# Zero matmuls in TensorE's waits, a moved VectorE split and two new GpSimd waits in a sparse-attention and retention layer

## The chip, the cores and the metric

The kernel runs on the 8 cores of one Trainium2 chip. Each core computes the 128 output rows of its own block of the sequence and shares nothing with the others but the memory. The time is that of the slowest core, in microseconds (us) on the device; the time before is 520.66 us, the median of 3 runs (520.12 to 521.8). The engines are named as the profile names them: PE (TensorE), DVE (VectorE), ACT (ScalarE), POOL (GpSimd) and SP (which issues the weight loads).

## The reference

One decoder layer on x (1 x 1024 x 1024, fp32). The input is normed and projected once; two mixers read that projection:

```
h = rmsnorm(x, g);  z = h @ w_in                       # q_a, kv_a, gates, q_r, k_r, v_r, g_r, m
A: 16 heads, 2 kv heads, width 64: softmax over compressed keys, over selected blocks
   and over a window of 512, summed with sigmoid gates
   compressed keys: gelu((32 rows + positions) @ w1) @ w2, one each 16 rows
B: retention, 4 heads, key 128, value 256, chunks of 128; layer-normed, times silu(g_r)
mix = (sigmoid(m_a) * (A @ w_a) + sigmoid(m_b) * (B @ w_b)) @ w_out
x = x + rmsnorm(mix);  f = (silu(h2 @ w_gate) * (h2 @ w_up)) @ w_down, h2 = rmsnorm(x)
x = x + rmsnorm(f)
```

The kernel computes each fp32 product in three matmuls (high by high, low by high, high by low part), so that every weight block of 128 x 2048 is loaded, rounded by ACT (or DVE) into a high part and subtracted by DVE (or POOL) into a low part before PE can use it.

## The kernel before, in words

Each engine runs one list of instructions in written order, and the lists meet in semaphores only. There are four stages.

Stage 1 goes over the 8 chunks of 128 tokens (the core's own chunk is the last, and earlier cores see zeros). `first_chunks_pe` multiplies chunks 0 and 1 by the four first weight blocks in parts (k-tiles 0 and 1, 2 and 3, 4 to 7), as these parts arrive: the block `B_KR` is loaded and split in two halves (`first_hi`, `first_lo`, then `block_hi`, `block_lo`), and k-tiles 4 to 7 wait for the second block. `x_gain_pool` on POOL applies the gain to the turned input (`x_gain`), `x_hi_act` and `x_lo_dve` split it (`x_lo` counts). Then POOL waits for the rope tables, rotates the keys, and `state_pe` sums the retention state per chunk while DVE adds it up.

Stage 2 projects the core's own rows (queries, gates, retention values), turns keys with `turn_pe`, computes the compressed keys in `mlp_pe` and the retention output. In `stage2_dve` the block `B_VR` (values of retention head 0) is split after `turned_cmp_dve` for `T_KC1` and `T_VC1`, the second halves of the inputs of the compressed keys and values. `stage2_pool` rotates the first half of the queries, issues two DMAs that wait for those two copies, rotates the retention queries, rotates the second half of the queries, then issues eight small DMAs (padding rows, second copies of the keys) and splits the attention values. `state_split_dve(1)` gives the low parts of the summed state for head 1 (`gs_lo` reaches 2), which `state_values_pe(1)` waits for. At the end DVE sets `q1`, works out the gates in place with `L1055` (add one), `L1057` (reciprocal) and `L1059` (times valid), and writes the low parts of the compressed keys and values (`L1064`, `L1066`; `cmp_lo` reaches 2). `first_scores_pe` waits for these before the first attention scores (`L1190`).

Stage 3 is the attention: 64 steps, software pipelined over the heads, with matmuls of other projections ("fillers": blocks `B_FILL` and on) between them. The low parts of the first fillers are made by `split_pool` (`L305`) at the start of `stage3_pool`, with `weigh_pool` for heads 0 and 1 between them; later ones in halves (`L312`).

Stage 4 projects the attention output, merges the branches, turns rows (`turn_rows`, `L1479`) and runs the FFN over 33 weight blocks. After the output projection PE waits for `h_row` (DVE's first half of the normed row), turns it, waits for the split turned rows (`rows_act(4)`, `rows_dve(4)`), projects, and then does the second half (`turn_rows(5)`, `rows_dve(5)`). SP loads a weight block when the block before it in its slot has been multiplied.

Of the kernel before, what the change touches and what calls it, by code (L numbers as in the profile page):

```python
# [13 lines left out]
F32 = mybir.dt.float32  # L14
# [5 lines left out]
P = 128  # L20
# [74 lines left out]
def layer(nc, xt_d, x_d, w_d, const_d, rope_d, pad_d, gain_d, out_d):  # L95
    with ExitStack() as ctx:
# [22 lines left out]
        bst, mv, lnv = tile(ctx, "ret_bn", [RH, 6]), tile(ctx, "ret_mean_var", [RH, 2]), tile(ctx, "ret_ln", [3, RH])  # L119
        ps = ctx.enter_context(nc.psum_tensor("ps", [P, 8, HALF], F32))  # L120
        ident = const[:, C_ID:C_ID + P]


        scb = ExitStack()
# [254 lines left out]

        def first_chunks_pe(pe):  # L380

            for b, bank, done in ((B_KR, 3, kr_done), (B_KV, 0, kv_done)):
                for k0, k1 in ((0, 2), (2, 4), (4, KC)):
                    for c in range(2):
                        if b == B_KR and k0 != 2:
                            pe.wait_ge(x_lo, c + 1 if k0 == 0 else x_n(c))
                        mm = project_pe(pe, ps[:, bank + c, :], *x_of(c), b, HALF, 4, k0, k1, wait=c == 0, count=False)
                        if k1 == KC:
                            mm.then_inc(done, 1)
# [217 lines left out]
        def x_gain_pool(pool, c, first=False):  # L607
# [5 lines left out]
            g = const[:, C_GT + k.start:C_GT + k.stop].unsqueeze(2).to_broadcast([P, k.stop - k.start, P])  # L613
            nc.gpsimd.tensor_tensor(xt[:, c % 2, k], xt[:, c % 2, k], g, ALU.mult).then_inc(x_gain, 1)

        def stage1_pool(pool):
            pool.wait_ge(gains_loaded, 16)
            for first in (True, False):
                for c in range(2):
                    x_gain_pool(pool, c, first)  # L620
            pool.wait_ge(rope_loaded, 16)

            def values_roped(c):
                pool.wait_ge(kv_out, c + 1)
                pool.wait_ge(kr_roped, max(c, 2))
                rope_pool(pool, rows[:, c, :], rt[:, 0:2 * P], rope[:, c, 0:96], 4, 32, kv_roped)
                pool.wait_ge(kv_roped, c + 1)

            def keys_roped(c):
                pool.wait_ge(kr_out, RH * (c + 1))  # L630
                rope_pool(pool, key_rows(c), rt[:], rope[:, c, 96:288], RH, 64, kr_roped)

            keys_roped(0)
            pool.wait_ge(kr_roped, 1)
            x_gain_pool(pool, 2)
            keys_roped(1)
            values_roped(0)
            values_roped(1)
            for c in range(2, CH):
                if c < OWN:  # L640
                    x_gain_pool(pool, c + 1)
                values_roped(c)
                if c >= WIN0:
                    pool.wait_ge(kw_out, c - WIN0 + 1)
                    rope_pool(pool, wrows[:, 0, c - WIN0, :], rt[:, 0:P], rope[:, c, 0:96], 2, 32, kw_roped)
                    pool.wait_ge(kw_roped, c - WIN0 + 1)
                keys_roped(c)
# [350 lines left out]
        def stage2_dve(dve):  # L998
# [14 lines left out]
            turned_keys_dve(dve, T_KS1)  # L1013
            dve.wait_ge(kr_roped, CH)
            nc.vector.tensor_scalar(qscale[:], const[:, C_DQ:C_DQ + RH], rs_own, None, ALU.mult).then_inc(q_scale, 1)
            turned_cmp_dve(dve, T_KC1)
            turned_cmp_dve(dve, T_VC1)
            split_dve(dve, B_VR)
            nc.vector.tensor_copy(maskr[:, 0:P], const[:, C_MASK + P:C_MASK + 2 * P]).then_inc(c2_set, 1)
            nc.vector.tensor_copy(maskr[:, P:2 * P], const[:, C_MASK:C_MASK + P]).then_inc(c2_set, 1)  # L1020
            nc.vector.tensor_copy(maskr[:, 2 * P:], const[:, C_MASK + 2 * P:C_MASK + N_MASK]).then_inc(c2_set, 1)
# [79 lines left out]
        def stage2_pool(pool):  # L1101
            pool.wait_ge(qa_out, 1)
            rope_pool(pool, qrow[:, 0:HALF], qt[:], const[:, C_ROPEA:C_ROPEA + 96], 8, 32, q_roped)

            for t, (i, x) in enumerate(((T_KC1, kcs), (T_VC1, vcs))):
                pool.wait_ge(t_act, i + 1)
                pool.wait_ge(t_dve, i + 1)
                pool.wait_ge(cmp_pos, t + 1)
                pool.dma_start(x[64:128, :, 0:15 * CPITCH], x[0:64, :, CPITCH:16 * CPITCH]).then_inc(cmp_up[t], 16)

            pool.wait_ge(q_roped, 1)
            pool.wait_ge(qr_out, RH)
            rope_pool(pool, qrr[:], qt[:], const[:, C_ROPER:C_ROPER + 192], RH, 64, qr_roped)
            pool.wait_ge(qr_roped, 1)
            pool.wait_ge(qa_out, 2)
            rope_pool(pool, qrow[:, HALF:D], qt[:], const[:, C_ROPEA:C_ROPEA + 96], 8, 32, q_roped)

            pool.wait_ge(pads_set, 2)
            for v in range(KV):
                pool.dma_start(klo[64:65, v, :], pad_d).then_inc(pads_loaded, 16)  # L1120
                pool.dma_start(klw[64:65, v, 0:NWIN * P], pad_d[:, WIN0 * P:S]).then_inc(pads_loaded, 16)

            pool.wait_ge(t_act, T_KW1 + 1)
            for v in range(KV):
                there, here = slice(64 * (1 - v), 64 * (1 - v) + 64), slice(64 * v, 64 * v + 64)
                for x in (kk, kkw):
                    w = S if x is kk else NWIN * P
                    pool.dma_start(x[there, v, 0:w], x[here, v, 0:w]).then_inc(keys_twice, 16)

            for n, (x, v) in enumerate(((vs[:], vS), (wrows[:, 1], vW))):  # L1130
                x = x.rearrange("p c (v d) -> p c v d", v=KV)
                nc.gpsimd.tensor_copy(v[:, :, :, 0:DH], x).then_inc(v_hi, 1)
                pool.wait_ge(v_hi, n + 1)
                nc.gpsimd.tensor_tensor(v[:, :, :, DH:P], x, v[:, :, :, 0:DH].bitcast(F32), ALU.subtract).then_inc(v_lo, 1)
# [279 lines left out]
            done.then_inc(att_p, 1)  # L1414

        def stage3_pool(pool):
            split_pool(pool, B_FILL + 1)
            for p in range(2):
                split_pool(pool, B_FILL + 2 + p)
                weigh_pool(pool, p)  # L1420
            for s in range(STEPS):
                if s % 4 == 1 and s // 4 + 4 < HEADS:
                    query_pool(pool, s // 4 + 4)
                if s % 8 == 3 and s >= 8:
                    pair_add(pool, nc.gpsimd, s // 8 - 1)
                if s % 4 == 3 and s + 6 < STEPS:
                    weigh_pool(pool, next_part(s - 1)[0])
                if s % 8 == 6 and s >= 8:
                    pair_lo(pool, nc.gpsimd, s // 8 - 1)
                if s == NORM_AT + RH:  # L1430
                    norm_pool(pool)
                for b in SPLIT_AT:
                    if s in (SPLIT_AT[b], SPLIT_AT[b] + 1):
                        half_split_pool(pool, b, s - SPLIT_AT[b])
# [120 lines left out]
        def stage4_pe(pe):  # L1555
            def turn_rows(i, done, src):
                pe.wait_ge(done, i % 2 + 1)
                rows_pe(pe, i, src)
# [13 lines left out]
            mix_whole_pe(pe, B_WO + 1, 7)  # L1572
            rows_project_pe(pe, "mix", B_WO + 2, 6, 1)
            rows_project_pe(pe, "mix", B_WO + 3, 7, 1)
            turn_rows(4, h_row, h2)
            rows_project_pe(pe, "h", B_FFN, gate_up_bank(0), 0)
            turn_rows(5, h_row, h2)
            rows_project_pe(pe, "h", B_FFN + 1, gate_up_bank(1), 0)
# [343 lines left out]
```

## Time and profile before

| what | value |
|---|---|
| median of the runs | 520.66 us |
| the profiled execution | 515.09 us |
| span of its slowest core (core 1) | 513.3 us |
| spans of the 8 cores | 506.8 to 513.3 us |
| PE, DVE, ACT, POOL busy | 90%, 73%, 58%, 48% |
| chain that ended last | PE 56%, DVE 20%, DMA 9%, ACT 8% |
| weight DMA in the last quarter | about 340 GB/s |

The profiled execution took 1.8 us more than the span of its slowest core, and 5.6 us less than the median. The granted clock in the profile is 1.00 where TensorE runs at 2.4 GHz and 0.50 where it runs at 1.2 GHz.

### The profile page before, as it was taken

The numbers are of one execution on the slowest core, as the hardware profiler recorded it, in microseconds if no ns is written. First come the engines' busy times: TensorE is split into PE (matmuls) and PEld (weight loads), VectorE is DVE, ScalarE is ACT, GpSimd is POOL, SyncE is SP. The second block draws the span as 40 slices with busy tenths as digits, with TensorE's granted clock in tenths as the row PEclk, the third lists the DMA queues.
The fourth block names the chain that finished last, engine by engine and source line by source line (L and its number), as shares of the span: only waits on it lengthen the run. The fifth ranks groups of instructions, "written<-read, shape, count | busy, mean of one in ns | idle before, by whom it ended". The sixth has DMA issues, their size and how long they took to land.

```text
span 513.3 us, 6771 instructions; the slowest of 8 cores (506.8 to 513.3 us)
## 1 busy us (share of the span) xinstructions
PE 463.9 (90%) x2461; PEld 388.5 (76%) x2461; DVE 372.8 (73%) x531; ACT 296.6 (58%) x477; POOL 243.8 (48%) x223
## 2 busy tenths in 40 slices
PE   0898999999999978949987899999889799999995
PEld 0686888888887878948866778888676477888873
DVE  1559639437419988885878977878856799987885
ACT  2655343342335664836894486777485759676773
POOL 2259735625614384676296897868782400000000
PEclk9999999999999999979998999999899999999999
DMA  7965121021042899523422332344479999999971
GB/s 164 335 245 203 67 82 66 18 83 41 1 179 93 271 290 327 149 83 95 151 82 84 110 137 82 121 154 161 154 233 284 337 344 335 343 350 339 342 275 41
DMA packets 15473, 93.08 MB, mean 181 GB/s; under 512 B 2000, under 2 KB 2128, under 8 KB 5968
## 3 DMA queue, kind: packets, MB, share of 16 engines
q1 hardware_dynamic: 14256, 88.67, 50.6%
q0 software_dynamic: 1184, 3.98, 3.0%
q8 instruction: 20, 0.33, 0.3%
q14 instruction: 13, 0.11, 0.1%
HBM read 90.25 MB, written 0.52 MB: 177 GB/s over the span
## 4 chain that ended last, share of the span: by engine, by line
PE 56%; DVE 20%; DMA 9%; ACT 8%; issue 4%; SPq 2%; POOL 1%; DVEq 0%; ACTq 0%; POOLq 0%
PE ps L329 15%; PE ps L331 15%; PE ps L330 15%; DVE w_lo_ring L325 4%; DMA rope_tables<-rope 4%; PE ps L1232 3%; DMA w_raw_last<-weights 3%; PE ps L1214 2%; DMA w_raw_ring<-weights 2%; DVE w_hi_ring L294 2%; DVE neg_max L1388 2%; ACT w_hi_ring L282 1%; DVE probs_T_lo_even L1292 1%; PE ps L1193 1%; PE ps L1521 1%
## 5 line engine op out<-in xcount | busy, mean ns | idle before, releaser
L325 DVE TENSOR_TENSOR w_lo_ring<-w_raw_ring,w_hi_ring 128x2048 fp32r<-128x2048 f32 (+1 forms) x35 | 81.1, 2331 | 13.9 <-ACT w_hi_ring L282 13.8
L282 ACT ACTIVATE w_hi_ring<-w_raw_ring 128x2048 fp32r<-128x2048 f32 (+1 forms) x38 | 71.0, 1878 | 24.9 <-DMA w_raw_ring<-weights 24.9
L312 POOL TENSOR_TENSOR w_lo_ring<-w_raw_ring,w_hi_ring 128x1024 fp32r<-128x1024 f32 x30 | 72.1, 2415 | 1.0 <-ACT w_hi_ring L288 1.0
L329 PE MATMUL ps<-w_hi_ring,x_T_hi_odd 128*128 128x512 f32 (+2 forms) x172 | 64.9, 377 | 3.3 <-DVE w_lo_ring L325 3.3
L330 PE MATMUL ps<-w_hi_ring,x_T_lo_odd 128*128 128x512 f32 (+2 forms) x172 | 63.3, 368 | 0.0
L331 PE MATMUL ps<-w_lo_ring,x_T_hi_odd 128*128 128x512 f32 (+2 forms) x172 | 63.3, 368 | 0.0
L540 DVE SCALAR_TENSOR_TENSOR ret_state_pre<-ps,const_table,ret_state_pre 128x512 f32<-128x512 f32 x48 | 33.1, 751 | 30.0 <-PE ps L331 30.0
L1413 POOL TENSOR_TENSOR probs_win_cmp<-probs_win_cmp,row_weight 128x640 f32<-128x640 f32 (+1 forms) x32 | 25.1, 804 | 38.8 <-DVE row_weight L1404 38.8
L329 PEld LDWEIGHTS ps<-w_hi_ring,x_T_hi_odd 128*128 128x128 f32 x172 | 32.8, 191 | 9.1 <-issue 3.0
L329 PE MATMUL ps<-w_hi_ring,x_T_hi_even 128*128 128x512 f32 x64 | 25.6, 400 | 14.2 <-DVE w_lo_ring L555 12.6
L329 PE MATMUL ps<-w_hi_ring,rows_T_hi 128*128 128x512 f32 x88 | 36.7, 417 | 1.9 <-DVE rows_T_lo L1504 1.9
L331 PEld LDWEIGHTS ps<-w_lo_ring,x_T_hi_odd 128*128 128x128 f32 x172 | 32.8, 191 | 5.5
L330 PEld LDWEIGHTS ps<-w_hi_ring,x_T_lo_odd 128*128 128x128 f32 x172 | 32.9, 191 | 4.3
L330 PE MATMUL ps<-w_hi_ring,rows_T_lo 128*128 128x512 f32 x88 | 35.2, 400 | 0.0
L331 PE MATMUL ps<-w_lo_ring,rows_T_hi 128*128 128x512 f32 x88 | 35.1, 399 | 0.0
L1292 DVE TENSOR_TENSOR probs_T_lo_even<-ps,probs_T_hi_even 128x512 fp32r<-128x512 f32 x32 | 21.9, 685 | 15.3 <-ACT probs_T_hi_even L1286 15.3
L1301 ACT ACTIVATE probs_sel<-ps,neg_max 128x1024 f32<-128x1024 f32 x16 | 17.9, 1118 | 23.2 <-DVE neg_max L1388 23.0
L1286 ACT ACTIVATE probs_T_hi_even<-ps 128x512 fp32r<-128x512 f32 x32 | 18.8, 600 | 13.7 <-PE ps L1214 13.7
L1292 DVE TENSOR_TENSOR probs_T_lo_odd<-ps,probs_T_hi_odd 128x512 fp32r<-128x512 f32 (+1 forms) x32 | 17.7, 552 | 10.8 <-ACT probs_T_hi_odd L1286 10.7
L330 PE MATMUL ps<-w_hi_ring,x_T_lo_even 128*128 128x512 f32 x64 | 25.4, 397 | 0.0
L331 PE MATMUL ps<-w_lo_ring,x_T_hi_even 128*128 128x512 f32 x64 | 25.4, 396 | 0.0
L329 PEld LDWEIGHTS ps<-w_hi_ring,x_T_hi_even 128*128 128x128 f32 x64 | 12.3, 191 | 17.1 <-issue 14.6
(334 smaller groups left out, 1368.9 us busy)
## 6 DMA issues: line engine op xcount, KB each, us to landing
w_raw_ring<-weights SPq DMA_DIRECT2D x52, 1024.0 KB, 7.3
w_raw_last<-weights SPq DMA_DIRECT2D x11, 1024.0 KB, 11.2
w_raw_late<-weights SPq DMA_DIRECT2D x6, 1024.0 KB, 10.4
x_rows<-x SPq DMA_DIRECT2D x8, 512.0 KB, 3.7
x_T_raw<-x_T SPq DMA_DIRECT2D x6, 512.0 KB, 4.6
w_raw_more<-weights SPq DMA_DIRECT2D x2, 1024.0 KB, 9.6
gain_rows<-gains POOLq DMA_DIRECT2D x3, 512.0 KB, 10.4
rope_tables<-rope SPq DMA_DIRECT2D x1, 1152.0 KB, 21.2
```

The costliest lines, as they stand in the source:

```text
L282: nc.scalar.activation(split_of(b)[0], raw_of(b), ACT.Copy).then_inc(block_hi, 1)
L312: done = nc.gpsimd.tensor_tensor(lo[:, at], raw_of(b)[:, at], hi[:, at].bitcast(F32), ALU.subtract)
L325: nc.vector.tensor_tensor(lo, raw_of(b), hi.bitcast(F32), ALU.subtract).then_inc(block_lo, 1)
L329: nc.tensor.matmul(out, xh_, wh_, start=first, stop=False)
L330: nc.tensor.matmul(out, xl_, wh_, start=False, stop=False)
L331: return nc.tensor.matmul(out, xh_, wl_, start=False, stop=last)
L540: nc.vector.scalar_tensor_tensor(out=G[:, f, :], in0=ps[:, 5 + i % 3, :], scalar=g, in1=G[:, f, :], op0=ALU.mult, op1=ALU.add).then_inc(g_ ...
L1232: mm = nc.tensor.matmul(ps[:, O_BANK, at].rearrange("p (a n) -> p a n", a=2), v, part[u % 2][0:w, :, j * P:(j + 1) * P], start=g in (0, 2) ...
L1286: nc.scalar.activation(pth[u % 2][:, s % 2, 0:w], ps[:, T_BANK + s % 2, 0:w], ACT.Copy).then_inc(pt_hi, 1)
L1292: nc.vector.tensor_tensor(ptl[u % 2][:, s % 2, 0:w], ps[:, T_BANK + s % 2, 0:w], pth[u % 2][:, s % 2, 0:w].bitcast(F32), ALU.subtract).the ...
L1301: nc.scalar.activation(out, src, ACT.Exp, bias=nm[:, p % 2, b:b + 1], accum_out=ls[:, p % 2, b:b + 1]).then_inc(att_exp, 1)
L1413: done = nc.gpsimd.tensor_tensor(x, x, w, ALU.mult)
```

## The change

A tile `zeros` (128 x 128) is set by POOL at its very start. `keep_busy_pe(bank, n)` issues n matmuls of that tile by itself into a PSUM bank that the next real matmul overwrites. Three groups (24, 16, 10) stand before the first real matmul, behind waits for `x_gain`, `x_lo` and `first_hi`; 14 before the k-tiles 4 to 7 of chunk 0; 26 before `turn_rows(4)` and 14 behind it. In stage 2 the DVE split of `B_VR` moves ahead of two copies, and POOL waits for `gs_lo` 2 before it rotates the second half of the queries. In stage 3 POOL waits for `cmp_lo` 2 before its first filler split.

```diff
+        zero = tile(ctx, "zeros", [P], FR)
...
         def first_chunks_pe(pe):
+            pe.wait_ge(zeros_set, 1)
+            for event, n in ((x_gain, 24), (x_lo, 16), (first_hi, 10)):
+                pe.wait_ge(event, 1)
+                keep_busy_pe(3, n)
             for b, bank, done in ((B_KR, 3, kr_done), (B_KV, 0, kv_done)):
                 for k0, k1 in ((0, 2), (2, 4), (4, KC)):
                     for c in range(2):
+                        if b == B_KR and k0 == 4 and c == 0:
+                            keep_busy_pe(0, 14)
...
+        def keep_busy_pe(bank, n):
+            for _ in range(n):
+                nc.tensor.matmul(ps[:, bank, 0:P], zero[:], zero[:], start=True, stop=True)
+
         def stage1_pool(pool):
+            nc.gpsimd.memset(zero[:].bitcast(F32), 0.0).then_inc(zeros_set, 1)
...
+            split_dve(dve, B_VR)
             turned_cmp_dve(dve, T_KC1)
             turned_cmp_dve(dve, T_VC1)
-            split_dve(dve, B_VR)
...
             pool.wait_ge(qa_out, 2)
+            pool.wait_ge(gs_lo, 2)
             rope_pool(pool, qrow[:, HALF:D], qt[:], const[:, C_ROPEA:C_ROPEA + 96], 8, 32, q_roped)
...
         def stage3_pool(pool):
+            pool.wait_ge(cmp_lo, 2)
             split_pool(pool, B_FILL + 1)
...
+            keep_busy_pe(gate_up_bank(0), 26)
             turn_rows(4, h_row, h2)
+            keep_busy_pe(gate_up_bank(0), 14)
             rows_project_pe(pe, "h", B_FFN, gate_up_bank(0), 0)
```

## Rows read from the trace of the kernel before

**Rows 1.** The page's costliest groups: busy, mean ns, then idle before and its releaser.

```profile
L329 PE MATMUL ps<-w_hi_ring,x_T_hi_even 128*128 128x512 f32 x64 | 25.6, 400 | 14.2 <-DVE w_lo_ring L555 12.6
```

**Rows 2.** The view of the cores: span and mean granted clock, cores 1, 3, 7.

```profile
core 1: 513.3 us, clock 0.982
...
core 3: 512.4 us, clock 0.980
...
core 7: 509.1 us, clock 0.980
```

**Rows 3.** Chain of waits, core 1: start us, length us, what.

```profile
165.06 1.31 PE ps L709 x12
...
219.25 4.56 DVE gates L1055
...
224.32 3.93 DVE gates L1059
```

**Rows 4.** Timeline of POOL, core 1: start us, length us, operation, idle before.

```profile
6.62 1.03 POOL L614 TENSOR_TENSOR x_T_raw<-x_T_raw,const_table 128x512 f32<-128x512 f32 x1 [6.17 <-DMA x_T_raw<-x_T]
...
202.37 0.55 POOL L1120 DMA_DIRECT2D sel_k_lo_pad<-pad  x1 [7.30 <-DVE win_cmp_k_lo_pad L1033]
...
219.16 9.04 POOL L305 TENSOR_TENSOR w_lo_ring<-w_raw_ring,w_hi_ring 128x2048 fp32r<-128x2048 f32 x2 [4.80 <-ACT w_hi_ring L282]
...
237.11 4.58 POOL L305 TENSOR_TENSOR w_lo_ring<-w_raw_ring,w_hi_ring 128x2048 fp32r<-128x2048 f32 x1
```

**Rows 5.** Timeline of DVE, core 1.

```profile
188.09 2.97 DVE L325 TENSOR_TENSOR w_lo_ring<-w_raw_ring,w_hi_ring 128x2048 fp32r<-128x2048 f32 x1 [1.71 <-ACT w_hi_ring L282]
...
193.92 2.24 DVE L883 TENSOR_TENSOR ret_state_pre_lo<-ret_state_pre,ret_state_pre_hi 128x1024 fp32r<-128x1024 f32 x1
...
240.22 0.21 DVE L1404 TENSOR_SCALAR row_weight<-row_sum_inv,gates 128x1 f32<-128x1 f32 x1
...
417.46 0.68 DVE L1504 TENSOR_TENSOR rows_T_lo<-ps,rows_T_hi 128x512 fp32r<-128x512 f32 x1
```

**Rows 6.** Timeline of DVE, core 3, at the end of stage 2.

```profile
222.34 0.19 DVE L1055 TENSOR_SCALAR gates<-gates 128x48 f32<-128x48 f32 x1
...
223.05 4.25 DVE L1059 TENSOR_SCALAR gates<-gates,const_table 128x16 f32<-128x16 f32 x1
```

**Rows 7.** Timeline of PE, core 3.

```profile
22.68 0.47 PE L329 MATMUL ps<-w_hi_ring,x_T_hi_even 128*128 128x512 f32 x1 [2.14 <-DVE w_lo_ring L325]
...
24.14 0.61 PE L329 MATMUL ps<-w_hi_ring,x_T_hi_even 128*128 128x512 f32 x1
...
27.53 0.42 PE L331 MATMUL ps<-w_lo_ring,x_T_hi_odd 128*128 128x512 f32 x1
...
225.69 0.28 PE L331 MATMUL ps<-w_lo_ring,ret_state_pre_hi 128*128 128x256 f32 x1
228.17 0.47 PE L1190 MATMUL ps<-sel_k_hi_twice,q_hi_lo 128*128 128x512 f32 x1 [2.20 <-DVE cmp_v_hi_lo L1066]
```

**Rows 8.** Timeline of PE, core 7, the first attention scores.

```profile
225.37 0.47 PE L1190 MATMUL ps<-sel_k_hi_twice,q_hi_lo 128*128 128x512 f32 x1 [2.21 <-DVE cmp_v_hi_lo L1066]
```

**Rows 9.** Timeline of PE, core 1.

```profile
229.11 0.76 PE L1190 MATMUL ps<-sel_k_hi_twice,q_hi_lo 128*128 128x512 f32 x1 [6.66 <-DVE cmp_v_hi_lo L1066]
...
230.53 0.31 PE L1192 MATMUL ps<-masks_r,ident_r 128*128 128x128 f32 x1
...
231.17 0.63 PE L1190 MATMUL ps<-win_cmp_k_hi_twice,q_hi_lo 128*128 128x512 f32 x1
...
408.01 0.66 PE L1479 MATMUL ps<-const_table,x_mid_gained 128*128 128x128 f32 x4 [2.15 <-DVE x_mid_gained L1707]
...
418.20 0.50 PE L329 MATMUL ps<-w_hi_ring,rows_T_hi 128*128 128x512 f32 x1 [0.48 <-DVE rows_T_lo L1504]
```

**Rows 10.** Busy time by windows, core 1; last columns: granted clock, DMA share, GB/s.

```profile
229.00:232.00 3.00, 2.89 (x8) 2.44 (x9) 0.67 (x2) 0.00 (x0) 0.00 (x0) 0.50 0.02 5
```

**Rows 11.** The same view of core 3.

```profile
192.00:202.00 10.00, 8.27 (x57) 8.07 (x56) 9.36 (x10) 3.36 (x4) 6.92 (x5) 0.83 1.00 312
```

More of the change, by code:

```diff
@@ L614, in x_gain_pool @@
             nc.gpsimd.tensor_tensor(xt[:, c % 2, k], xt[:, c % 2, k], g, ALU.mult).then_inc(x_gain, 1)
+        zeros_set = sem("zeros_set")
+        def keep_busy_pe(bank, n):
+            for _ in range(n):
+                nc.tensor.matmul(ps[:, bank, 0:P], zero[:], zero[:], start=True, stop=True)
         def stage1_pool(pool):
+            nc.gpsimd.memset(zero[:].bitcast(F32), 0.0).then_inc(zeros_set, 1)
             pool.wait_ge(gains_loaded, 16)
```

## The prediction

> **What bounds the kernel now.** I read the view of the cores first. The time is the slowest core's, and cores 1 and 3 end within 0.9 us of each other while core 7 ends 4.2 us before core 1 [rows 2]. So a gain counts only as far as every late core has it, and the sum below is made for three cores and not for one.
>
> Then the chain of waits of core 1. It is PE for most of its length, and PE is 90% busy, so a change can save time only where PE stands still or runs at the half clock. One place stands out. At the end of stage 2 two tiny DVE operations, the gates of 128x48 and 128x16, take 4.56 and 3.93 us [rows 3]. The timeline of POOL says why: from 219.16 it runs the first two filler splits, 9.04 us for both, 4.5 each [rows 4], and each DVE operation lasts until a POOL split ends (219.16 + 4.5 = 223.7 and 228.2). On core 3 the same first operation came before POOL's split and took 0.19 us, while the second fell under it and took 4.25 [rows 6]. So one or both are blocked, by core. The compressed keys' low parts stand behind them, and PE's first scores wait for those: 6.66 us of idle on core 1 [rows 9], 2.20 on core 3 [rows 7], 2.21 on core 7 [rows 8]. Behind the wait the clock is granted at 0.50, the 1.2 GHz level, for about 3 us [rows 10].
>
> Does time won there reach the end? From the first scores to the end of the span it is 513.3 - 229.11 = 284.2 us on core 1, 512.4 - 228.17 = 284.2 on core 3, 509.1 - 225.37 = 283.7 on core 7 [rows 2, 7 to 9]. The cores arrive up to 3.7 us apart and stay that far apart: the rest follows the first scores one for one, weight stream included.
>
> **The change part by part.** *GpSimd's wait for the compressed keys.* Without the split beside them the two gate operations cost about 0.19 us each [rows 6] instead of 4.56 + 3.93 on core 1 and 4.25 on core 3. That takes 8.1 us off DVE's path on core 1 and 4.1 on core 3. PE's idle is shorter than that, so what is late next is PE itself, with the last state matmuls: the idle goes and no more. Gain 6.7 on core 1, 2.2 on cores 3 and 7. Queued behind the new wait on POOL are three filler splits and the weighing of heads 0 and 1. Without the blocking the low parts are ready about 1.5 us after 219.25, so POOL starts some 1.5 us later than at 219.16 and has its first split at about 225.3. PE wants it only behind two rounds of scores, two retention products and half a filler, some 9 us after its new start at 222.4. The POOL queue of 4.5 + 4.5 + 1.5 + 4.6 + 1.5 = 17 us ends near 238, before the fifth attention step. Cost 0 (without that cover, 1.5).
>
> *The clock behind it.* The window of 3.0 us at granted 0.50 has 2.9 us of PE work [rows 10]; without the idle it takes half: 1.4 us less. Bounds 0 and 1.5.
>
> *GpSimd's wait for gs_lo, and the moved split.* The second half of the queries' rotation now starts after DVE's low parts of head 1. In the trace that rotation overlaps the DVE split at 188.09 (2.97 us) and the state split at 193.92 (2.24 us) [rows 5]; alone a split of 2048 columns takes 2.29 us and the state split half of that for half the columns, 1.2. So up to 0.7 + 1.0 = 1.7 us comes off the chain to `state_values_pe(1)`, behind which PE is busy until the last state matmul. Against that, moving the split of `B_VR` ahead puts the two copies about 2.3 us later. POOL's two DMAs wait for them, and so does the rotation of the retention queries queued behind: it slides under the very DVE operations that the other rotation left. At worst it takes as much as was freed and one POOL operation of 1.3 us more. I take 1.3, with ends -0.8 and 1.7. The moved split itself gives PE its block 0.5 us sooner, but the next block's load is what is waited for next: 0. Behind the new wait on POOL stand the rotation (4.6 us), eight DMA issues and the value splits; POOL now idles 7.30 us before the first of these DMAs [rows 4], which covers a start 5 us later. Cost 0; without that cover, 0 to 2.
>
> *Clock in stage 2.* Core 3 has 0.83 granted over 192 to 202 us [rows 11], so 3.4 us at 0.50, half of which would be saved: 1.7, less PE's idle in it, 1.4. Shorter waits may keep the clock or not; I take half, 0.7, ends 0 and 1.4. Core 1 has nothing to win here.
>
> *Zero matmuls in the first block.* What one costs is not in the trace. A transpose of 128 columns with its own weight load has 1.31 / 12 = 0.109 us [rows 3]. At the half clock a mask matmul and a 512-column one take 231.17 - 230.53 = 0.64 us together [rows 9]; eight of 512 columns take 27.53 - 24.14 = 3.39, 0.424 each [rows 7], which leaves 0.21 for the mask. The lower end is a quarter of a 512-column matmul, 0.106 at the half and 0.053 at the full clock. I take 0.21 and 0.11, as the new ones all load weights. They start at 7.65 [rows 4]. If PE stays at the half clock for as long as core 3 did at 24.14, 3.4 us, 16 of them fall there, and the other 34 of 50 make 3.7: first real matmul at 14.8 instead of 12.6 [rows 1]. Its 24 matmuls then take 24 x 0.228 = 5.5 at full clock: 20.3, and the 14 zeros 1.5: 21.8. The second block is there at about 22.6 on core 3 [rows 7], so the delay is covered. The first matmuls' gain is nothing either, as the wait for that block only grows. What can be won is behind it: on core 3 the clock fell at 24.14 and eight matmuls ran at 0.424 instead of 0.228, 1.6 us. Part of that is hidden, for the rope tables' load stands on the chain beside it (4% of it). I take 0.8 for core 3, ends -0.8 and 1.6, and 0 for core 1.
>
> The Trainium skill, in "TensorE: Matmul & The Clock Gate", section "Back-to-back issue gap", gives about 81 ns for a sustained 128-column matmul with its weight load. By it the 34 take 2.8 us and the 26 below 2.1, and the loss in the output rows would vanish; the transposes' 109 ns is a row of this kernel and is used.
>
> *Zero matmuls in the output rows.* 26 x 0.11 = 2.9 us against an idle of 2.15 [rows 9]: the transposes start up to 0.7 late, of which ACT's running split hides 0.3. The matmuls behind run at full clock and save up to 1.3 us, but then PE waits: at 418.20 it had waited 0.48 for DVE's `rows_T_lo` [rows 9], which ran at 417.46 behind a full DVE queue [rows 5]. So the gain becomes a longer wait there. I take 0, ends -0.7 and 0.9.
>
> **Sum.** Core 3: 0.8 + 1.3 + 0.7 + 2.2 + 1.4 = 6.4, so 512.4 - 6.4 = 506.0. Core 1: 1.3 + 6.7 + 1.4 = 9.4, so 503.9. Core 7: 1.3 + 2.2 + 1.4 = 4.9, so 504.2; the others end lower. The slowest becomes core 3 at 506.0, 7.3 us under 513.3. With the 1.8 us around the span the profiled execution would be 507.8 instead of 515.09. The median lies 5.6 us above that execution; I carry the difference over: 520.66 - 7.3 = 513.4.
>
> **The rivals.** (a) *Only the unblocking.* POOL's rotations collide as before, core 3's clock stays, first block gives nothing: 2.2 + 1.4 = 3.6 us on core 3, time 517.1. For it: the late retention rotation. Against it: the DVE split at 193.92 then has at most one POOL operation beside it. Chance 0.23.
>
> (b) *All late cores are of the kind of core 1*, or core 3 gets every upper end (1.6 + 1.7 + 1.4 + 2.2 + 1.5 = 8.4): 9.4 to 10 us, time 511. For it: which core is late, and whether one or two gate operations are blocked, is a matter of a few tenths. Chance 0.15.
>
> (c) *Slower.* The two filler splits, 4.5 us each, now run under the first maxima, exponentials and row weights. If a DVE operation there were blocked in each, it costs 8.8 us on the path of heads 0 and 1, which decides as soon as both fall on it: 513.4 + 8.8 = 522.2. Against it: at 240.22 a DVE row weight took 0.21 us [rows 5] while a POOL split ran from 237.11 to 241.69 [rows 4]. Chance 0.05.
>
> (d) *It doesn't do what it says*: the gate operations stay long because other POOL work takes the place, or the gain ends in a wait for weights: 520.7. Against it the constant 284 us. Chance 0.05.
>
> **How the numbers follow.** The forecast, 5 to 9 us, has 0.52; with (a), (b), (c), (d) that is 1. Predicted 513.4. The range takes in (a) at 517.1 and (b) at 511 with their own error: 510.2 to 517.6. 0.3% is 1.6 us, about what a measurement here tells from no change. Faster by more: 0.52 + 0.23 + 0.15 = 0.90; within: 0.05; slower: 0.05.
>
> **What would show it.** Right: `L1055` and `L1059` near 0.2 us on all cores, POOL's first `L305` behind them, PE without idle before the first `L1190`, granted clock 1.00 there; still 284 us from there to the end; core 3's kind of core the slowest. The state split at 193.92 near 1.2 us shows the gs_lo term; zeros 0.11 us apart the filler price; the second block's matmuls on core 3 at 0.228 spacing the clock term. A longer wait before `L329` behind `rows_T_lo` shows that the output rows give nothing. The prediction is wrong if PE still idles over 1 us before the first scores, if the stretch behind grows past 286 us, or if PE comes to the second weight block late.

## The result and the profile after

The changed kernel takes 516.2 us (median of 9 runs), the kernel before 519.1 us beside it: ratio 0.9937, 95% interval 0.9912 to 0.9962. That is 3.3 us faster (2.0 to 4.6), where I had forecast 7.3. All ratios below are to the kernel before on the same chip, and 1% is 5.2 us. Some executions of any of these kernels run with one die at a lower clock; they are left out of every ratio here, and of the table below, where for that reason the moved split alone is missing, because its one profiled execution was such a one.

The view of the cores of the changed kernel, profiled at 516.93 us (the slowest, two in the middle, and the fastest):

```profile
core 1: 508.4 us, clock 0.991
...
core 3: 502.6 us, clock 0.993
...
core 5: 510.5 us, clock 0.989
core 6: 515.1 us, clock 0.987
```

The order of the cores has changed: core 3, one of the two last before [rows 2], is now the first, 12.5 us ahead of core 6. Two things lie behind these spans. The gain is at the end of stage 2. Timeline of DVE, core 1, then of POOL, then of PE:

```profile
196.78 1.23 DVE L898 TENSOR_TENSOR ret_state_pre_lo<-ret_state_pre,ret_state_pre_hi 128x1024 fp32r<-128x1024 f32 x1
...
221.08 0.19 DVE L1070 TENSOR_SCALAR gates<-gates 128x48 f32<-128x48 f32 x1
...
221.79 0.24 DVE L1074 TENSOR_SCALAR gates<-gates,const_table 128x16 f32<-128x16 f32 x1
...
222.63 9.18 POOL L306 TENSOR_TENSOR w_lo_ring<-w_raw_ring,w_hi_ring 128x2048 fp32r<-128x2048 f32 x2 [6.43 <-DVE cmp_v_hi_lo L1081]
...
224.12 0.28 PE L332 MATMUL ps<-w_lo_ring,ret_state_pre_hi 128*128 128x256 f32 x1
224.24 0.40 PE L1206 MATMUL ps<-sel_k_hi_twice,q_hi_lo 128*128 128x512 f32 x1
...
235.38 0.60 PE L1230 MATMUL ps<-const_table,probs_sel 128*128 128x128 f32 x4
```

The two gate operations take 0.19 and 0.24 us where they took 4.56 and 3.93 [rows 3], because POOL's split now begins behind them, released by the compressed values' low part. The state split takes 1.23 us instead of 2.24 [rows 5]. All eight cores of the changed kernel show these numbers within 0.01 us. PE's last state matmul starts at 224.12 and its first scores at 224.24, and the 6.66 us of idle [rows 9] is gone.

The loss is at the start. Timeline of PE, core 6:

```profile
8.62 10.90 PE L628 MATMUL ps<-zeros 128*128 128x128 f32 x50 [8.62 <-POOL x_T_raw L621]
19.32 0.73 PE L330 MATMUL ps<-w_hi_ring,x_T_hi_even 128*128 128x512 f32 x1
19.86 0.63 PE L331 MATMUL ps<-w_hi_ring,x_T_lo_even 128*128 128x512 f32 x1
20.28 0.63 PE L332 MATMUL ps<-w_lo_ring,x_T_hi_even 128*128 128x512 f32 x1
...
23.70 0.51 PE L331 MATMUL ps<-w_hi_ring,x_T_lo_odd 128*128 128x512 f32 x1
24.04 0.39 PE L332 MATMUL ps<-w_lo_ring,x_T_hi_odd 128*128 128x512 f32 x1
24.26 0.39 PE L330 MATMUL ps<-w_hi_ring,x_T_hi_even 128*128 128x512 f32 x1
...
27.01 1.68 PE L628 MATMUL ps<-zeros 128*128 128x128 f32 x14
28.52 0.44 PE L330 MATMUL ps<-w_hi_ring,x_T_hi_even 128*128 128x512 f32 x1
```

The 50 zero matmuls take 10.90 us, 0.218 each. The 14 behind the first real matmuls, the same instruction, take 1.51 us until the next one starts, 0.11 each. So all fifty ran at half pace, and the real matmuls behind them as well: 0.43 us apart (19.86 to 20.28), and 0.22 apart only from 24.04 (24.04 to 24.26). Ten microseconds of zero matmuls had not raised the clock, and PE came to the second weight block at 28.52, without a wait, where the kernel before had waited for it on core 3 until 22.68 [rows 7].

The granted clock doesn't tell this. The view by windows, PE of core 6 (its last columns: granted clock, DMA share, GB/s):

```profile
8.60:19.30 10.70, 10.68 (x50) 1.00 1.01 325
19.30:24.00 4.70, 4.70 (x13) 1.00 0.94 311
```

It says 1.00 in both stretches although the spacing is that of the half clock (a 512-column matmul takes 0.424 at half clock in [rows 7]). At the start of a span the spacing has to be read, not this column.

I read four points on all cores of each profiled execution and took means over the eight; they serve for all experiments below ("blocked" counts the cores with both gate operations blocked, by their 6.6 to 6.7 us of idle; "span" is the mean of the cores, not the slowest; "both waits + moved split" is the run of 12; the kernel of 6 has 12.4, 21.8, 220.9, 505.6 and 0):

```
kernel                      1st real  2nd weight  first   span   blocked
                            matmul    block       scores
before                        11.4      20.6      225.6   510.2    4
changed                       17.8      26.7      225.4   509.7    0
without first zeros           11.6      21.0      221.3   506.3    0
first zeros alone             17.9      26.5      232.3   518.4    6
cmp wait alone                12.0      21.4      222.8   506.6    0
gs wait + moved split alone   11.8      21.4      225.0   509.9    1
gs wait alone                 11.4      20.8      224.8   509.4    3
both waits                    11.4      21.0      220.2   504.2    0
both waits + moved split      11.3      21.2      221.0   504.1    0
ones for zeros                18.2      26.9      225.3   511.3    0
wide zeros                    12.6      21.3      221.6   507.0    0
```

From the first scores to the end it is 284.6 us before, 284.2 in the changed kernel, and 283 to 286 in all of these. Most of what a kernel wins or loses is decided before the first scores. Not all of it is: PE's first transposes of the attention weights come 12.64 to 13.86 us behind the first scores on the cores of the kernel before (12.94 on average) and 11.13 to 11.14 on all eight of the changed one. That is the clock behind the wait, 1.8 us on average. On core 1 it is 224.24 to 235.38 above, 11.14 us, where the kernel before took from 229.11 [rows 9] to here, 12.64:

```profile
241.75 0.60 PE L1214 MATMUL ps<-const_table,probs_sel 128*128 128x128 f32 x4
```

### The profile page after: what moved, and what is told of

It reads as the page before. It is cut to its first block, busy times and chain, and to the rows that moved or that the text cites. A ratio compares the mean times of both kernels' runs of the same rounds, so it can differ in the third digit from the quotient of the medians.

```text
span 515.1 us, 6982 instructions; the slowest of 8 cores (502.6 to 515.1 us)
## 1 busy us (share of the span) xinstructions
PE 479.2 (93%) x2565; PEld 404.2 (78%) x2565; DVE 365.5 (71%) x531; ACT 296.9 (58%) x477; POOL 244.6 (47%) x224
## 4 chain that ended last, share of the span: by engine, by line
PE 61%; DVE 16%; DMA 11%; ACT 7%; issue 3%; POOL 1%; DVEq 0%; SPq 0%; ACTq 0%; POOLq 0%
PE ps L330 16%; PE ps L332 16%; PE ps L331 16%; DMA w_raw_ring<-weights 5%; DMA gain_rows<-gains 3%; DVE w_lo_ring L326 3%; PE ps L628 2%; PE ps L1230 2%; PE ps L1248 2%; DVE w_hi_ring L295 2%; DVE neg_max L1404 2%; DVE probs_T_lo_even L1308 2%; PE ps L759 1%; PE ps L1209 1%; DVE probs_T_lo_odd L1308 1%
## 5 line engine op out<-in xcount | busy, mean ns | idle before, releaser
L326 DVE TENSOR_TENSOR w_lo_ring<-w_raw_ring,w_hi_ring 128x2048 fp32r<-128x2048 f32 (+1 forms) x35 | 83.1, 2388 | 15.2 <-ACT w_hi_ring L283 15.1
L621 POOL TENSOR_TENSOR x_T_raw<-x_T_raw,const_table 128x1024 f32<-128x1024 f32 (+1 forms) x10 | 19.9, 1993 | 14.0 <-DMA x_T_raw<-x_T 13.9
## 6 DMA issues: line engine op xcount, KB each, us to landing
w_raw_late<-weights SPq DMA_DIRECT2D x6, 1024.0 KB, 11.2
```

What stands on the lines that cost most here:

```text
L326: nc.vector.tensor_tensor(lo, raw_of(b), hi.bitcast(F32), ALU.subtract).then_inc(block_lo, 1)
```

## The experiments

In every experiment the tile of zeros, its memset on POOL and PE's wait for it are in the kernel, also where no zero matmul is left; PE's first real matmul comes at 11.3 to 12.0 us in those, on average, against 11.4 before (with the zeros of the second gap alone at 12.4).

My theory after the traces: the zeros of the first block cost about 5 us, the two waits on GpSimd give about 8. The rival: the gain was made in full and lost later, in attention or to the weights' stream.

**1. The changed kernel without the first block's zeros.**

```diff
-            for event, n in ((x_gain, 24), (x_lo, 16), (first_hi, 10)):
-                pe.wait_ge(event, 1)
-                keep_busy_pe(3, n)
...
-                        if b == B_KR and k0 == 4 and c == 0:
-                            keep_busy_pe(0, 14)
```

> The changed kernel without the 50 and the 14 zero matmuls of the first block (PE's wait for the zeros tile and POOL's 0.2 us memset stay). Theory: the 50 zeros of the changed kernel ran 0.218 us apart, 10.9 us in all, and held the first real matmul back from about 12.6 to 17.6 to 19.3 us; stage 1 ended 0 to 8 us later by core, 5 on average. Without them stage 1 ends again at 159.4 to 163.9 and the rest of the change gives all that was forecast: some 4 to 5 us faster than the changed kernel, 511 to 512 (ratio to the kernel before 0.985 +- 0.003). Rival, the gain was lost behind the first scores (longer waits in attention, weights): the time stays within 1 us of the changed kernel's 516.2 (ratio 0.994), and PE's waits in the attention steps grow by what stage 1 gave back.

Measured: 510.9 us, ratio 0.9837 (0.981 to 0.9863). Against the changed kernel's 0.9937 that is 1.0% or 5.2 us faster, give or take 1.9 (each ratio is to the kernel before on its own chip). Its second block starts at 21.0 on average instead of 26.7, and the first scores at 221.3 instead of 225.4. The rival falls: the stretch behind is 285.0 us, against 284.2 in the changed kernel, so nothing was lost there that comes back. Timeline of PE, its slowest core 5:

```profile
13.13 0.77 PE L330 MATMUL ps<-w_hi_ring,x_T_hi_even 128*128 128x512 f32 x1 [13.13 <-DVE w_lo_ring L557]
...
22.40 0.47 PE L330 MATMUL ps<-w_hi_ring,x_T_hi_even 128*128 128x512 f32 x1 [0.63 <-DVE w_lo_ring L326]
```

PE again waits for the second block; the idle that the zeros were to fill had been free.

**2. The kernel before with the first block's zeros alone** (the same lines added, with the tile, its memset and PE's wait for it).

> The kernel before with only the 50 and 14 zero matmuls of the first block. Theory: slower by what they hold the second weight block's matmuls back, 3 to 5 us (ratio 1.006 to 1.010), part of which the rope tables' load hides; PE still idles before the first scores, since DVE's gate operations are blocked as before. Rival (my forecast's term): they cost nothing or give up to 0.8 us, ratio 0.998 to 1.000; then the 5 us later end of stage 1 came from something else of the change.

Measured: 524.4 us, ratio 1.0097 (1.0076 to 1.0117), 5.0 us slower, give or take 1.1. The loss is the same in both surroundings within the error, so no dependence on the waits shows. Two more cores than before have both gate operations blocked, which the mean of the first scores (6.7 us later) shows in part.

**3. The kernel before with only the wait for the compressed keys' low parts.**

```diff
         def stage3_pool(pool):
+            pool.wait_ge(cmp_lo, 2)
             split_pool(pool, B_FILL + 1)
```

> The kernel before with only GpSimd's wait for the compressed keys' low parts ahead of its first filler split. Theory: the two gate operations take 0.2 us on every core, PE's idle of 2.2 to 6.7 us before the first scores goes and the clock behind it stays at full: 3.6 us off the cores of the kind of core 3, 8 off those of core 1, so 3.6 to 5 off the slowest, 514 to 515.5 (ratio 0.991 +- 0.003). Rival: the splits now collide with the first attention steps' DVE operations and give 1 to 2 us back, ratio 0.996.

Measured: 512.4 us, ratio 0.9859 (0.9836 to 0.9882): 7.3 us, more than either theory gave for the slowest core. One line gives the greater part of what there is to win. The state split, which this line doesn't touch, stays long. Timeline of DVE, its slowest core 5:

```profile
195.79 2.24 DVE L893 TENSOR_TENSOR ret_state_pre_lo<-ret_state_pre,ret_state_pre_hi 128x1024 fp32r<-128x1024 f32 x1
...
222.34 0.19 DVE L1065 TENSOR_SCALAR gates<-gates 128x48 f32<-128x48 f32 x1
...
223.05 0.24 DVE L1069 TENSOR_SCALAR gates<-gates,const_table 128x16 f32<-128x16 f32 x1
```

The feared collision of the splits with the first attention steps doesn't show: from the first scores to the end it is 283.9 us on average.

**4. Only the wait for gs_lo and the moved split.**

```diff
+            split_dve(dve, B_VR)
             turned_cmp_dve(dve, T_KC1)
             turned_cmp_dve(dve, T_VC1)
-            split_dve(dve, B_VR)
...
             pool.wait_ge(qa_out, 2)
+            pool.wait_ge(gs_lo, 2)
```

> The kernel before with only GpSimd's wait for gs_lo ahead of the second half of the queries' rotation and the split of B_VR moved ahead of the two turned copies. Theory: PE's wait for the state's low part falls from 1.9 to 0.9 us and the half clock in stage 2 goes on some cores: 1.3 + 0.7 = 2 us off, ratio 0.996. Rival: what is won there goes into the longer idle before the first scores, because the blocked gate operations end when POOL's splits end and PE waits for them: 0, ratio 1.000; only beside the other wait it would count.

Measured: 516.0 us, ratio 0.9926 (0.9899 to 0.9953), 3.8 us. That is more than its own worth, and the timelines of DVE and POOL say how. Core 1, and then core 5, the slowest:

```profile
195.13 1.23 DVE L893 TENSOR_TENSOR ret_state_pre_lo<-ret_state_pre,ret_state_pre_hi 128x1024 fp32r<-128x1024 f32 x1
...
219.44 0.19 DVE L1065 TENSOR_SCALAR gates<-gates 128x48 f32<-128x48 f32 x1
219.46 9.13 POOL L306 TENSOR_TENSOR w_lo_ring<-w_raw_ring,w_hi_ring 128x2048 fp32r<-128x2048 f32 x2 [4.90 <-ACT w_hi_ring L283]
...
220.15 3.96 DVE L1069 TENSOR_SCALAR gates<-gates,const_table 128x16 f32<-128x16 f32 x1
```

```profile
218.93 9.04 POOL L306 TENSOR_TENSOR w_lo_ring<-w_raw_ring,w_hi_ring 128x2048 fp32r<-128x2048 f32 x2 [4.79 <-ACT w_hi_ring L283]
219.02 4.54 DVE L1065 TENSOR_SCALAR gates<-gates 128x48 f32<-128x48 f32 x1
...
224.08 3.92 DVE L1069 TENSOR_SCALAR gates<-gates,const_table 128x16 f32<-128x16 f32 x1
```

Seven of eight cores are now of the first kind, with one blocked operation and 2.2 us of idle; before, four were. Hundredths of a microsecond decide it. On core 1 DVE starts its first gate operation 0.02 us ahead of POOL's split (219.44 and 219.46), where in the kernel before it came 0.09 behind (219.25 and 219.16) [rows 3, 4]; on the six others it is 0.00 to 0.02 ahead, and on core 5 it is 0.09 behind. So a shift of a tenth of a microsecond between the two engines saves such a core 4.4 us of idle (2.2 instead of 6.6), beside what the edit is worth by itself. That the shorter state split is what brings DVE forward is argued and not shown. The clock adds to the gain: on these seven cores PE idles 2.2 us and its first transposes come 11.2 us behind the first scores, where the four cores of the kernel before with the same idle took 12.8 to 12.9. There the clock fell behind the idle, here it didn't; why is not shown. Core 5 still has both blocked, and it ends 3.0 us behind the next (514.5 against 511.5 us).

**5. The changed kernel without any zeros** (these lines too, beside those of 1).

```diff
-            keep_busy_pe(gate_up_bank(0), 26)
             turn_rows(4, h_row, h2)
-            keep_busy_pe(gate_up_bank(0), 14)
```

> The changed kernel without any zero matmul, those of the output rows left out too. Theory (my forecast's term): the output rows' zeros give 0, since what the clock returns becomes a longer wait for the low parts of the rows; the time is within 1 us of the kernel without the first block's zeros, ratio 0.9837 +- 0.002. Rival A: 26 x 0.11 against an idle of 1.2 to 2.9 us holds the transposes back and costs up to 0.7 us on the slowest core: ratio 0.982. Rival B: the full clock behind them gives up to 1.3 us: then this is slower, 0.986.

Measured: 509.9 us, ratio 0.9835 (0.9787 to 0.9884), against 0.9837 with the output rows' zeros (1): no gain and no cost of theirs shows, though the interval leaves room for 2.5 us either way. The timeline of PE shows the exchange. The changed kernel, core 1:

```profile
399.11 3.02 PE L628 MATMUL ps<-zeros 128*128 128x128 f32 x26
401.96 0.63 PE L1496 MATMUL ps<-const_table,x_mid_gained 128*128 128x128 f32 x4
402.34 1.76 PE L628 MATMUL ps<-zeros 128*128 128x128 f32 x14
404.00 0.50 PE L330 MATMUL ps<-w_hi_ring,rows_T_hi 128*128 128x512 f32 x1
...
412.12 0.50 PE L330 MATMUL ps<-w_hi_ring,rows_T_hi 128*128 128x512 f32 x1 [1.90 <-DVE rows_T_lo L1521]
```

And this kernel, core 1:

```profile
395.54 0.66 PE L1491 MATMUL ps<-const_table,x_mid_gained 128*128 128x128 f32 x4 [2.15 <-DVE x_mid_gained L1719]
397.61 0.50 PE L330 MATMUL ps<-w_hi_ring,rows_T_hi 128*128 128x512 f32 x1 [1.41 <-DVE rows_T_lo L1516]
...
398.19 0.63 PE L332 MATMUL ps<-w_lo_ring,rows_T_hi 128*128 128x512 f32 x1
...
405.73 0.50 PE L330 MATMUL ps<-w_hi_ring,rows_T_hi 128*128 128x512 f32 x1 [0.32 <-DVE rows_T_lo L1516]
```

Here zeros do hold a clock that is already full: no half-clock matmul follows, where without them eight run 0.43 us apart. But the wait for the next low parts is 1.90 us instead of 0.32, and from the first projection to that wait's end it is 8.12 us in both (404.00 to 412.12, 397.61 to 405.73). DVE sets this stretch, not PE's clock. Ahead of it the zeros cost this core something: from where PE comes to a stop, or to the zeros, to the first projection it is 4.89 us with them (399.11 to 404.00) and 4.22 without (393.39, that is 395.54 less its 2.15 of idle, to 397.61). These 0.67 us are too few to show in the time.

**6. The changed kernel with the 14 zeros of the second gap, without the 50.**

```diff
-            for event, n in ((x_gain, 24), (x_lo, 16), (first_hi, 10)):
-                pe.wait_ge(event, 1)
-                keep_busy_pe(3, n)
```

> The changed kernel without the 50 zeros ahead of the first real matmul; the 14 in the gap before the second weight block stay. Theory: PE is at the full clock there, they take 1.6 us in a gap of 0.6 to 1.5 us, so they cost up to 1 us or keep the full clock that core 3 lost once (1.6 us): ratio 0.982 to 0.986 against 0.984 without them. Rival, that they too are part of what was lost in stage 1: 0.988 or more.

Measured: 513.2 us, ratio 0.9866 (0.9815 to 0.9916). The six runs fall in two groups, 509.3 to 509.8 (two) and 513.1 to 513.4 (four). The second block starts at 21.8 on average, without a wait on seven of eight cores, and none has half-clock matmuls behind it. Whether the 14 zeros cost a microsecond or two in some executions or nothing stays open; no gain of theirs shows against 0.9837 without them (1).

**7. Ones for zeros.**

```diff
-            nc.gpsimd.memset(zero[:].bitcast(F32), 0.0).then_inc(zeros_set, 1)
+            nc.gpsimd.memset(zero[:].bitcast(F32), 1.0).then_inc(zeros_set, 1)
```

> The changed kernel with its idle tile filled with ones instead of zeros (the products are never read). Theory A: the operands' values don't matter, a 128-column matmul that loads its own weights keeps PE too little busy for the clock: still 0.218 us apart, the first real matmuls behind them 0.427 apart for some 4 us, time 515 to 517. Theory B: zeros don't count as work for the clock, ones do: the clock rises during the 50, the later ones come 0.11 apart, the first real matmul at 14 to 16 us and at 0.228 spacing, time 511 to 513.

Measured: 517.1 us, one execution. Timeline of PE, core 6:

```profile
7.81 10.90 PE L628 MATMUL ps<-zeros 128*128 128x128 f32 x50 [7.81 <-POOL x_T_raw L621]
18.51 0.73 PE L330 MATMUL ps<-w_hi_ring,x_T_hi_even 128*128 128x512 f32 x1
19.04 0.63 PE L331 MATMUL ps<-w_hi_ring,x_T_lo_even 128*128 128x512 f32 x1
19.47 0.63 PE L332 MATMUL ps<-w_lo_ring,x_T_hi_even 128*128 128x512 f32 x1
```

10.90 us to the hundredth, and the real matmuls behind at half pace. So the value of the operands is not the reason.

**8. Twelve zero matmuls of 512 columns instead of fifty of 128.**

```diff
-            for event, n in ((x_gain, 24), (x_lo, 16), (first_hi, 10)):
+            for event, n in ((x_gain, 6), (x_lo, 4), (first_hi, 2)):
                 pe.wait_ge(event, 1)
-                keep_busy_pe(3, n)
+                keep_busy_wide_pe(3, n)
...
+            wide = zero[:].unsqueeze(1).to_broadcast([P, 4, P])
+            for _ in range(n):
+                nc.tensor.matmul(ps[:, bank, :], zero[:], wide, start=True, stop=True)
```

> The changed kernel with 12 zero matmuls of 512 columns (6, 4 and 2 at the same three waits) instead of the 50 of 128 columns; the 14 in the second gap stay. Theory A (form matters, not values): matmuls as wide as the real ones raise the clock as real ones do, some 4.3 us after the first (10 at 0.427), so the first real matmuls run at 0.228 from the start; they come 0.5 to 2.5 us later than in the kernel before and the first chunks end at about the same time: 510 to 512, ratio 0.984. Theory B (zeros don't raise the clock in any form): the real ones are still 0.427 apart for 4.3 us behind them, and the kernel is 1 to 2 us slower than without the zeros: ratio 0.987.

Measured: 511.3 us, ratio 0.9845 (0.9791 to 0.9899). Timeline of PE, core 6:

```profile
7.30 5.43 PE L634 MATMUL ps<-zeros 128*128 128x512 f32 x12 [7.30 <-POOL x_T_raw L621]
12.56 0.41 PE L330 MATMUL ps<-w_hi_ring,x_T_hi_even 128*128 128x512 f32 x1
12.80 0.40 PE L331 MATMUL ps<-w_hi_ring,x_T_lo_even 128*128 128x512 f32 x1
...
18.69 1.68 PE L628 MATMUL ps<-zeros 128*128 128x128 f32 x14
21.61 0.47 PE L330 MATMUL ps<-w_hi_ring,x_T_hi_even 128*128 128x512 f32 x1 [1.25 <-DVE w_lo_ring L326]
```

The form is the reason: the columns are about the same in number (12 x 512 = 6144 against 50 x 128 = 6400), but behind wide zeros the real matmuls are at full pace from the first (12.56 to 12.80) on this core, and on every core at most two are not, where seven to eleven were in the kernel before. Whether it is the width of one matmul or the number of weight loads (12 against 50) isn't separated. And no gain shows: the ratio is that of the kernel without any zeros on the same chip (0.9835, experiment 5), each to within some 0.005. PE starts the second block at 21.3 on average, as without zeros (21.0), and on six of eight cores it waits for it. So what a warm start can give in this block lies under the arrival of the next. Core 3 of this kernel shows the other end of it: timeline of PE, and the view by windows (busy time of PE, PEld, DVE, ACT, POOL, then granted clock, DMA share, GB/s):

```profile
22.68 0.76 PE L330 MATMUL ps<-w_hi_ring,x_T_hi_even 128*128 128x512 f32 x1 [4.49 <-DVE w_lo_ring L326]
```

```profile
23.00:28.00 5.00, 5.00 (x14) 3.90 (x14) 2.62 (x3) 1.81 (x2) 0.00 (x0) 0.58 1.01 342
```

Where the first block is done early, the wait grows, to 4.49 us here, and the clock falls behind it all the same.

**9 and 10. The wait for gs_lo alone, and the moved split alone.**

```diff
             pool.wait_ge(qa_out, 2)
+            pool.wait_ge(gs_lo, 2)
```

> The kernel before with only GpSimd's wait for gs_lo. The pair of this wait and the moved split gave 3.8 us although the pair's own terms were forecast at 2.0. Theory: the pair's own worth is 1 to 2 us, and the rest is a shift of the blocked gate operations: where DVE comes to the first gate operation before GpSimd's filler split, PE idles 2.2 us instead of 6.7, and the pair makes DVE earlier. If the wait is what brings DVE forward (state split 1.23 instead of 2.24 us), this alone gives most of it: 6 or more of 8 cores with 2.2 us of idle, ratio 0.993 +- 0.002. Rival: the moved split is what counts and this gives 0 to 1 us, ratio 0.998 to 1.000, with as many cores at 6.7 us as before.

```diff
+            split_dve(dve, B_VR)
             turned_cmp_dve(dve, T_KC1)
             turned_cmp_dve(dve, T_VC1)
-            split_dve(dve, B_VR)
```

> The kernel before with only the split of B_VR moved ahead of the two turned copies. Theory: GpSimd's two DMAs and rotations start some 2 us later and run beside DVE's head copies and state split; nothing is won, ratio 0.998 to 1.003, the state split still 2.2 us long. Rival: PE gets its weight block earlier and this is the half that gives the 3.8 us of the pair, ratio 0.993.

Measured: 517.2 us, 0.9968 (0.9922 to 1.0013), and 520.0 us, 1.0062 (1.0005 to 1.0118), which is if anything slower. The wait alone shortens the state split to 1.23 us on all eight cores and leaves three cores with both gates blocked, so five are of the other kind, where I had expected six or more; the moved split alone leaves the state split at 2.23 to 2.25 us on seven of eight and five cores with both gates blocked. Neither alone gives the 3.8 us of the pair. Both intervals are wide, so how the pair's 3.8 divide stays open; the traces show only that the pair leaves the fewest cores (one) with both gates blocked.

**11 and 12. Both waits without the moved split; and both waits with it, a second run of kernel 5.**

```diff
             pool.wait_ge(qa_out, 2)
+            pool.wait_ge(gs_lo, 2)
...
         def stage3_pool(pool):
+            pool.wait_ge(cmp_lo, 2)
```

> The kernel before with both of GpSimd's waits, and neither the moved split nor any zeros. With the wait for the compressed keys' low parts in place no gate operation is blocked, so only the gs_lo wait's own worth is left: theory 0.5 to 1.7 us under the wait alone (0.9859), so ratio 0.983 to 0.985. Rival: it adds nothing, 0.986.

For the second, the moved split as above comes to these.

> The changed kernel without any zeros once more, beside the three others on one chip. Theory: the moved split adds nothing to the two waits, so this and the kernel with both waits agree within 0.7 us, at 0.983 to 0.985. Rival: the moved split is worth 1 us or more, and this is faster by that.

Measured on one chip: 0.9815 (0.9778 to 0.9852) and 0.9806 (0.9772 to 0.984), 508.6 and 508.3 us; both are a little below the 0.983 to 0.985 that I had expected, by less than their intervals. No worth of the moved split shows beside the waits: the two differ by 0.5 us, and each is known to 2. Against 0.9859 for the first wait alone the second adds 0.0044, or 2.3 us, give or take 2.2. These are the fastest kernels of the study: the two waits, no zeros, 9.6 to 10.1 us under the kernel before and some 6 under the changed one.

## Why the prediction came out as it did

The time lay in the range by luck. The sum was wrong in two of its terms, by 6 us one way and 3.7 the other, and they hid each other. The 3.3 us gained are under the 5 to 9 that I thought likeliest, and near the 3.6 of rival (a), which is not what happened: the first block did not give nothing, it cost 5. The kernel before also ran 1.5 us faster beside the changed one (519.1) than when it was put on record (520.66); 0.9937 of 520.66 is 517.4, just under my upper end of 517.6. By terms, in us gained:

| step | forecast (core 3) | measured |
|---|---|---|
| zeros of the first block | 0.8 | -5.2 +- 1.9 (changed against 1), -5.0 +- 1.1 (2) |
| unblocked gates and the clock behind | 2.2 + 1.4 = 3.6 | 7.3 +- 1.2 (3) |
| gs_lo, moved split, clock in stage 2 | 1.3 + 0.7 = 2.0 | 2.3 +- 2.2 beside the first wait (11) |
| zeros of the output rows | 0 | 0 +- 2.5 (5) |
| sum | 6.4 | 4.4; 3.3 +- 1.3 measured |

**The step that failed first** is the one that begins "If PE stays at the half clock for as long as core 3 did at 24.14, 3.4 us, 16 of them fall there". The 3.4 us came from a row of 512-column matmuls, and I applied it to 128-column ones that each load their weights. Fifty took 10.90 us, not 3.4 + 3.7; the first real matmul came at 17.8 on average, not 14.8; seven to twelve half-pace intervals came behind it, none saved (seven to eleven before). So the second block began at 26.7 instead of the forecast's "about 22.6", and "the delay is covered" was false by some 6 us, of which 5 reached the end. The price at half clock, 0.21, was right to 0.01; what was wrong was for how many of them it holds. My lower end for the term, -0.8, was no bound at all: had the clock not risen, 50 x 0.21 = 10.5 us could be worked out from the same rows, and it should have been an end of the range and a rival with a chance. The sign that I had named, "if PE comes to the second weight block late", is the one that came.

The Trainium skill, in "TensorE: Matmul & The Clock Gate", section "Back-to-back issue gap", gives about 81 ns for a 128-column matmul with its weight load, sustained. The zeros here took 218 ns at half pace and 108 to 110 at full (26 from 399.11 to 401.96 on core 1): the measurement decides, and the transposes' 109 ns was the right row.

**The second failed term** is the size of the unblocking. The mechanism is right to the row: 0.19 and 0.24 us on all cores, no idle before the first scores, full clock. But I took core 3's 3.6 us because core 3 would be the slowest core of the one profiled execution, and carried the 5.6 us by which the median lay above that execution over as a constant. Experiments 2, 4 and 9 speak against a constant of a core: with the gates and POOL's split as they were six, one or three of eight cores have both gates blocked, and which comes first is a matter of a tenth of a microsecond (4). In executions other than the profiled one the mean core of the kernel before is at 511 to 516 us (514 on the chip of experiment 3), where the profiled one has 510.2; with the wait in place it is at 506 to 507, a gain of 7, but only 3.6 against the profiled one. I have no traces of those executions, so that their cores are mostly of the blocked kind is argued and not shown. Rival (b), that all late cores are of the kind of core 1, described this term; with the fifty zeros beside it, it could not show in the sum.

**A contradiction that the total hides.** The sum counts 1.4 us of clock behind the first scores, and the sign that I named keeps 284 us from there to the end, where it should have been near 283. The clock term is there: 1.50 us on core 1, 1.8 on average, at the first transposes. But the stretch to the end is only 0.4 shorter on average (284.6 and 284.2). Up to the first projection of the normed rows it is 181.3 us before, 180.0 in the changed kernel and 179.3 in experiment 3; from there to the end it is 103.3, 104.3 and 104.6, and 103.4 to 105.7 in the other kernels of the table. Whether the FFN gives the microsecond back, or this is scatter between single executions, isn't shown.

**What held.** The stretch from the first scores to the end in its size: 284.2 on average, though single cores now lie between 281.6 and 287.4, where the three that I had read lay between 283.7 and 284.2. The state split at "near 1.2": 1.23. The output rows: nothing that shows, with the longer wait for `rows_T_lo` as forecast (0.48 to 1.90 on core 1) and the transposes' delay inside the 0.7 forecast (0.67 there). The cost of POOL's later splits: none shows, and rival (c) doesn't occur. Core 3 as the slowest did not hold: it was the fastest.

## What to carry to other kernels

A filler (a matmul whose result nobody reads, issued to keep PE busy) is paid in full whenever the clock doesn't rise under it: price it at half pace for all of its count before pricing what it may win, and ask first whether the stretch ends in a wait for a load, because then even a filler that raises the clock may gain nothing, as the wide ones did here. Where a tiny operation on one engine sometimes falls behind a long one on another, the order between them is worth more than anything that shifts it: one wait ahead of the long operation gave 7.3 us, while an edit that only shifted the two against each other gave 3.8, in part by luck. And the slowest core of one profiled execution is one draw: price a step for the kind of core that is blocked, and ask in how many executions one of the eight is of that kind.

## What was not expected of the hardware

- 128-column matmuls that each load their weights, back to back for 10.90 us, left the next ones at half pace; twelve of 512 columns (5.4 us) brought full pace. Zeros and ones behave alike.
- The same 128-column form did hold a clock that was full already: 26 and 14 of them in the output rows, and no half-pace matmul behind them, where without them eight ran at 0.43 us apart.
- PE's idle of 2.2 us before the first scores cost the clock on four cores of the kernel before (12.8 to 12.9 us to the first transposes) and on none of the seven with the same idle in experiment 4 (11.2 us).
- The granted clock shown at the start of the span is 1.00 (8.60 to 24.00 on core 6) while the matmuls there run at half pace.
